# One more early area for the experts' weights, and a new order at the end of latent attention and in the router's loop

## Chip, core, metric

The kernel runs on one core of a Trainium2 chip. The metric is the device time of one execution in microseconds (us); a comparison takes the median of several executions.

## What is computed

Two blocks run one after the other on 256 tokens of 1024 features. The change touches the first one: per layer a mixer (latent attention in layer 0, a short convolution in layer 1) and a mixture of 32 experts.

```python
def _attend(q, k, v, scale): ...      # softmax(q k^T) v, 8 heads, keys of latents and context

x = x + g1 * (_attend(q_l, k_all, v_all, scale) @ w_o)         # layer 0: latent attention
f_lat = _modulate(x, norm_ffn_g[i], sh2, sc2)                   # both layers
g_prob = softmax(h @ w_group); e_logits = h @ w_expert          # the router
...
(silu(xb @ w_gate[e]) * (xb @ w_up[e])) @ w_down[e]             # each of 32 experts
x = x + g2 * y
```

The shifts, scales and gates (sh, sc, g) are products of two condition vectors with w_mod, 12 column steps of 512 per layer. The second block (a state-space mixer, a dilated attention, two gated feed-forward layers) is not touched.

## The kernel before

One program per engine is written out by hand in the order in which it runs; engines meet at counting semaphores, which each engine raises in its own order, so a wait for one result is also a wait for all that stands ahead of it on the engine that makes it. The stages are: latent attention (`Mla`, 0 to some 221 us), experts of layer 0 (`Moe`, to some 706), convolution (`Conv`, to some 793), experts of layer 1 (to some 1281), then the second block.

**Weights.** SyncE (SP) issues almost every weight transfer, in one queue and in program order. Six ring slots of 4096 values per partition hold them; a matrix of 2 MB takes a slot for its plain values and later the next one for its rounded high part. ScalarE writes the high part (`round_scalar`, L323, two halves; `round_piece_scalar`, L343, four quarters), VectorE the low part (`rest_vector`, L333; `rest_piece_vector`, L353). A product of high and low parts is three passes: high by high, high by low, low by high (`product3`, L820, matmuls on L830).

**Expert stages.** Each expert has six halves of 1 MB: gate 0, up 0, gate 1, up 1, down 0, down 1; half n belongs to expert n // 6, and there are 192 in a stage. `half_areas` (L100) gives each a place: the 12 halves of the ring slots and five areas more: IDLE (the idle context stream), ONCE and SQUARED (second halves of the two buffers that hold the last two w_mod steps), SPARE and SPARE + 1 (the normed tokens `A`, free once they have been turned to rows). Halves 0 to 16 go to a place that is free at the stage's start; ONCE is used once, and the other 16 areas are then reused in turn, so that from half 20 on half n waits until half n - 16 has been read. `fetch_halves` (L1587) issues them by `order`, SP waiting at each for its place. TensorE works x by x: gate and up (16 matmuls, L1665), add, gather, turn, down (8 matmuls, L1674).

**Router.** For each of two tiles of 128 tokens, eight matmuls over the feature tiles (L1706) make 36 logits; a matmul waits for its tile of shifted values from ScalarE (L1863). VectorE then chooses (L1955 to L2031), TensorE ranks (L1725 to L1727) and gathers the rows of the first team (L1751, L1755), then expert 0 begins.

**Latent attention.** Its weights are followed by 16 w_mod steps of later stages: four are summed on VectorE (`SummedSteps`, L531; raw step in slot 4 or 5, freed by VectorE), twelve are packed into one held bank on TensorE (`PackedSteps`, L602), one or two behind the scores of each head by the table `at_head` (L1067). When step 11 is done ScalarE copies the bank (L612), TensorE turns the rows (`turn_tensor`, L614) and VectorE closes (L634 to L644). Banks are handed out in turn: whoever takes one waits for the engine that emptied it last. Per head: scores (L1219, L1220), softmax (VectorE L1466 to L1473, ScalarE L1341), `turns` (L818, ScalarE copies on L1349), `values` (L1237, VectorE splits the result into high and low, L1478 and L1480). Then w_o, two chunks of four output tiles, three passes of 8 matmuls each (24 a tile); the first pass of the first tile needs the high part of all eight heads.

## Time and profile before

| | us |
|---|---|
| median of 3 runs (2102.72 to 2106.85) | 2105.34 |
| profiled execution, its own time | 2100.91 |
| span of its instructions | 2099.1 |
| TensorE busy | 2017.9 |
| VectorE busy | 1155.1 |
| ScalarE busy | 764.5 |
| granted TensorE clock, mean | 0.993 |

The span is what lies between the first and the last instruction of the profiled execution. TensorE's busy time covers pipelined matmuls whose ends are modelled, so 96% is not 96% of its peak. The page's slices of 52.5 us show the transfers at 419 to 424 GB/s through nearly all of both expert stages and at 121 to 204 GB/s in most of the second block.

### The profile page before, as it was taken

The page shows a single profiled execution, that of the slowest core. Times are in us where ns is not written, and L with a number is a line of the kernel's source. Part 1 is how long each engine was busy: PE and PEld are TensorE (multiplying, and loading weights), DVE is VectorE, ACT ScalarE, POOL GpSimd, SP SyncE. Part 2 cuts the span into 40 slices and gives each one's busy share as a digit, 9 for nine tenths or more (in the row PEclk, how much of TensorE's full clock was granted, in tenths as well). Part 3 has the DMA queues.
Part 4 walks back from the last instruction along what each step waited for, and adds up shares of the span by engine and source line. Part 5 has one row for each costly group of instructions (what it writes and reads, how often), then busy time and mean ns, then how long its engine had stood idle before and what let it go on. Part 6 is the DMA issues. An engine that isn't in the chain of part 4 may idle for free.

```text
span 2099.1 us, 30779 instructions
## 1 busy us (share of the span) xinstructions
PE 2017.9 (96%) x13002; PEld 1436.1 (68%) x13002; DVE 1155.1 (55%) x1936; ACT 764.5 (36%) x1191; POOL 203.4 (10%) x187
## 2 busy tenths in 40 slices
PE   6999999999998999999999989998999999999998
PEld 3856644444443896444444438987999999999998
DVE  3844533333222765333332328988699675778983
ACT  4333211111111542111111118867555454445552
POOL 0000000000000000000000000034145100003530
PEclk9999999999999999999999999999999999999999
DMA  9889899999999868999999995463555554435552
GB/s 357 301 292 352 355 423 423 423 423 423 424 423 419 312 248 339 423 424 423 422 424 424 422 397 204 162 202 121 161 167 175 201 173 121 128 111 172 170 182 92
DMA packets 211421, 621.08 MB, mean 296 GB/s; under 512 B 16272, under 2 KB 99536, under 8 KB 161872
## 3 DMA queue, kind: packets, MB, share of 16 engines
q1 hardware_dynamic: 207152, 613.58, 75.8%
q10 hardware_dynamic: 4128, 5.49, 0.8%
q8 instruction: 105, 1.72, 0.3%
q14 instruction: 36, 0.29, 0.0%
HBM read 617.95 MB, written 1.08 MB: 295 GB/s over the span
## 4 chain that ended last, share of the span: by engine, by line
PE 74%; DMA 18%; DVE 4%; ACT 2%; issue 1%; SPq 1%; POOL 0%; DVEq 0%; ACTq 0%
PE bank L830 34%; PE bank L1665 14%; DMA ring<-in_moe_w_up 11%; PE bank L1674 7%; PE bank L818 3%; DMA residual<-in_moe_w_up 2%; PE bank L1644 2%; PE bank L1681 2%; DMA normed<-in_moe_w_down 1%; DMA normed<-in_moe_w_up 1%; PE bank L602 1%; PE bank L888 1%; PE bank L1175 1%; PE bank L889 1%; DMA ring<-in_w_mod 1%; PE bank L894 1%
## 5 line engine op out<-in xcount | busy, mean ns | idle before, releaser
L830 PE MATMUL bank<-normed_rounded,ring_rounded 128*128 128x256 f32 x3424 | 415.1, 283 | 0.4 <-ACT normed_rounded L950 0.3
L830 PEld LDWEIGHTS bank<-normed_rounded,ring_rounded 128*128 128x128 f32 x3424 | 410.4, 189 | 2.6 <-ACT normed_rounded L950 1.3
L1665 PE MATMUL bank<-ring,arena 128*64 128x512 f32 x1536 | 349.8, 593 | 19.0 <-DMA ring<-in_moe_w_up 19.0
L338 DVE TENSOR_TENSOR ring_rounded<-ring,ring_rounded 128x2048 fp32r<-128x2048 f32 (+1 forms) x128 | 285.5, 2273 | 69.4 <-ACT ring_rounded L329 69.4
L830 PE MATMUL bank<-arena_rounded,ring_rounded 128*128 128x256 f32 (+1 forms) x2288 | 290.5, 286 | 3.8 <-DVE arena_rounded L1478 2.0
L830 PEld LDWEIGHTS bank<-arena_rounded,ring_rounded 128*128 128x128 f32 x2288 | 279.3, 189 | 7.7 <-DVE arena_rounded L1478 2.4
L1665 PEld LDWEIGHTS bank<-ring,arena 128*64 128x64 f32 x1536 | 114.6, 137 | 239.1 <-issue 237.3
L2086 DVE TENSOR_TENSOR arena<-arena,bank 64x512 f32<-64x512 f32 x64 | 43.5, 679 | 364.9 <-ACT arena L1883 364.9
L329 ACT ACTIVATE ring_rounded<-ring 128x2048 fp32r<-128x2048 f32 (+1 forms) x128 | 226.4, 1820 | 37.5 <-DMA ring<-in_ffn_w_down 32.0
L2079 DVE SCALAR_TENSOR_TENSOR arena_rounded<-bank,arena,arena_rounded 64x512 fp32r<-64x512 f32 x128 | 96.0, 750 | 226.2 <-ACT arena_rounded L1899 224.2
L1883 ACT ACTIVATE arena<-bank 64x512 f32<-64x512 f32 x64 | 38.2, 596 | 386.6 <-PE bank L1665 386.6
L1674 PE MATMUL bank<-ring,arena 128*64 128x512 f32 x768 | 175.3, 598 | 1.9 <-ACT arena L1890 1.9
L1899 ACT ACTIVATE arena_rounded<-bank,arena 64x512 fp32r<-64x512 f32 x128 | 87.5, 684 | 240.4 <-PE bank L1674 238.7
L818 PEld LDWEIGHTS bank<-mats_rounded,arena 128*128 128x128 f32 (+1 forms) x630 | 77.0, 171 | 80.0 <-issue 59.8
L1674 PEld LDWEIGHTS bank<-ring,arena 128*64 128x64 f32 x768 | 51.4, 136 | 91.3 <-issue 82.2
L1665 PE MATMUL bank<-normed,arena 128*64 128x512 f32 x240 | 107.6, 593 | 4.3 <-DMA residual<-in_moe_w_up 4.3
L818 PE MATMUL bank<-mats_rounded,arena 128*128 128x128 f32 (+1 forms) x630 | 106.0, 291 | 4.3 <-ACT arena L2797 3.0
L3252 DVE SCALAR_TENSOR_TENSOR arena<-arena,cols 128x256 f32<-128x256 f32 x176 | 93.6, 532 | 6.3
L1681 PE MATMUL bank<-arena_rounded 128*128 128x256 f32 x512 | 78.3, 295 | 1.1 <-DVE arena_rounded L2079 1.0
L1644 PE MATMUL bank<-arena_rounded 128*128 128x256 f32 x448 | 78.7, 299 | 0.0
L3274 POOL TENSOR_TENSOR arena<-arena 128x256 f32<-128x256 f32 x44 | 63.9, 1452 | 123.2 <-ACT arena L3192 123.2
L1681 PEld LDWEIGHTS bank<-arena_rounded 128*128 128x128 f32 x512 | 65.9, 190 | 3.5 <-issue 2.1
(319 smaller groups left out, 2458.9 us busy)
## 6 DMA issues: line engine op xcount, KB each, us to landing
ring<-in_moe_w_up SPq DMA_DIRECT2D x96, 1024.0 KB, 25.2
ring<-in_moe_w_gate SPq DMA_DIRECT2D x96, 1024.0 KB, 23.9
ring<-in_moe_w_down SPq DMA_DIRECT2D x96, 1024.0 KB, 23.8
ring<-in_ffn_w_up SPq DMA_DIRECT2D x44, 1024.0 KB, 6.7
ring<-in_w_mod SPq DMA_DIRECT2D x20, 2048.0 KB, 12.9
ring<-in_ssm_w_in SPq DMA_DIRECT2D x12, 2048.0 KB, 8.1
ring<-in_ffn_w_down SPq DMA_DIRECT2D x10, 2048.0 KB, 7.9
arena<-in_moe_w_gate SPq DMA_DIRECT2D x16, 1024.0 KB, 24.0
```

Source lines behind the costliest of these rows:

```text
L329: e.activation(ring.rounded[(self.number + 1) % RING][:, cols].bitcast(F32R), ring.slots[self.number % RING][:, cols], ACT.Copy).then_inc( ...
L338: e.tensor_tensor(ring.rounded[slot][:, cols].bitcast(F32R), ring.slots[slot][:, cols], ring.rounded[(self.number + 1) % RING][:, cols], A ...
L818: return e.transpose(out, in_, self.mats_rounded[0:rows, 0, 0:rows])
L830: end = e.matmul(out, lhs.bitcast(F32R), rhs.bitcast(F32R), start=start and n == 0 and k == 0, stop=stop and n == 2 and k == n_k - 1)
L1644: end = e.matmul(out, f[:, t, feats].bitcast(F32R), mine[:, t, hot].bitcast(F32R), start=t == 0 and f is self.f_high, stop=t == self.NT - ...
L1665: ends[i] = e.matmul(bank[rows, :], xt[:, n * KD // 2 + j, :], weights[:, j, :], start=n == 0 and j == 0, stop=n == 1 and j == KD // 2 - 1)
L1674: end = e.matmul(bank[n * cap:(n + 1) * cap, :], self.ht[x][:, k, :], weights[:, i, n * 512:(n + 1) * 512], start=k == 0, stop=k == KF - 1)
L1681: return e.matmul(self.acc(kk), y[:, kk * P:(kk + 1) * P].bitcast(F32R), back.bitcast(F32R), start=first and kk % 2 == 0, stop=last and kk ...
L1899: e.activation(self.y[x % 2][1][0:cap, n * BANK:(n + 1) * BANK].bitcast(F32R), banks.of(key, "y", x)[n * cap:(n + 1) * cap, :], ACT.Copy, ...
L2079: e.scalar_tensor_tensor(y[cap:2 * cap, cols].bitcast(F32R), bank[rows, :], self.slot_weight[x % 2][rows, :], y[0:cap, cols], ALU.mult, AL ...
L3252: e.scalar_tensor_tensor(buf, self.PB[:, s, j, q:q + T], w3[:, q:q + 1], buf, ALU.mult, ALU.add).then_inc(*dve.up())
L3274: e.tensor_tensor(self.H[:, m, :], self.acc[:, s, 0, :], self.acc[:, s, 1, :], ALU.mult).then_inc(*pool.up(key, "h", m))
```

## The change

1. The first half of the first of the two w_mod buffers, RESULTS, takes half 5 (down 1 of expert 0) at the stage's start. It lies where the experts' results are written later, so it is used once only. It waits for the turn of w_mod step 11 and stands third from the end of the early halves. Halves 6 to 17 move up by a place, and so does the place of every later half.
2. Latent attention, end: packed step 11 goes from head 6 to behind the values of head 6; the turned rows go behind the first output tile of w_o; the two roundings of w_o's first chunk go in quarters, two in head 6 and two behind head 7, with the last values between them on VectorE.
3. Latent attention, beginning, on VectorE: the root and scale of the queries' latents come ahead of the summed steps, which are cut in pieces of four tiles.
4. Router: the loop over the feature tiles is the outer one.

```diff
-    areas = dict(enumerate((IDLE, s[0], s[1], ONCE, s[2], s[3], *s[4:], SQUARED, SPARE, SPARE + 1)))
-    order = [n for n in areas if n != 3 and n < 15] + [3, 15, 16]
-    freed = [areas[n] for n in areas if n != 3]
+    areas = dict(enumerate((IDLE, s[0], s[1], ONCE, s[2], RESULTS, *s[3:], SQUARED, SPARE, SPARE + 1)))
+    order = [n for n in areas if n not in (3, 5) and n < 16] + [3, 16, 5, 17]
+    freed = [areas[n] for n in areas if n not in (3, 5)]
...
-        self.at_head = {0: (0, 1), 1: (2, 3), 2: (4,), 3: (5, 6), 4: (7, 8), 5: (9,), 6: (10, 11), 7: ()}
+        self.at_head = {0: (0, 1), 1: (2, 3), 2: (4,), 3: (5, 6), 4: (7, 8), 5: (9,), 6: (10,), 7: ()}
...
-            if h == MLA_HEADS - 1:
-                self.packed.turn_tensor(e, w)
             if h:
                 values(h - 1)
+        self.packed.step_tensor(e, w, 11)
         values(MLA_HEADS - 1)
...
-            if m:
+            if m == 0:
+                self.packed.turn_tensor(e, w)
+            else:
                 self.squares.tile_tensor(e, w, m - 1, False)
...
+            if h == MLA_HEADS - 2:
+                for q in (0, 1):
+                    self.w_o[0].round_piece_scalar(e, w, q)
             turned(h)
-            if h == MLA_HEADS - 2:
-                self.packed.rows_scalar(e, w)
-            if h >= MLA_HEADS - 2:
-                self.w_o[h - MLA_HEADS + 2].round_scalar(e, w)
+        for q in (2, 3):
+            self.w_o[0].round_piece_scalar(e, w, q)
+        self.packed.rows_scalar(e, w)
+        self.w_o[1].round_scalar(e, w)
...
-        self.summed.step_vector(e, w, 0)
         scaled(self.CQ, 4, SEQ, "cq", "g_q")
-        self.summed.step_vector(e, w, 1)
+        self.summed.step_vector(e, w, 0, range(0, 4))
         for m in range(2):
             w.wait_ge(*pe.at("ckv", m))
             e.tensor_copy(self.CKV[:, m, :], banks.of("ckv", m)[:, :]).then_inc(*dve.up("ckv", m))
+        self.summed.step_vector(e, w, 0, range(4, KD))
+        self.summed.step_vector(e, w, 1, range(0, 4))
         scaled(self.CKV, 2, T, "ckv", "g_kv")
+        self.summed.step_vector(e, w, 1, range(4, KD))
...
             if h == last:
-                self.w_o[0].rest_vector(e, w)
+                for q in (0, 1):
+                    self.w_o[0].rest_piece_vector(e, w, q)
...
+        values(last - 1)
+        for q in (2, 3):
+            self.w_o[0].rest_piece_vector(e, w, q)
+        values(last)
         self.packed.close_vector(e, w)
-        values(last - 1)
-        values(last)
         self.w_o[1].rest_vector(e, w)
...
+                        RESULTS: (self.results_area, (k.pe, ("mod turn", layer, 11)))}
...
-        for t in range(NT):
-            for i in range(KD):
-                w.wait_ge(*act.at(key, "x", i))
+        for i in range(KD):
+            w.wait_ge(*act.at(key, "x", i))
+            for t in range(NT):
```

TensorE at the end of latent attention, from packed step 10 on (L602, bank_2 is the held bank of the packed steps; L818 turns, L1237 values, L830 the first output tile), as a difference:

```order
 L602 MATMUL bank_2<-ring_4,arena 32x512 x8
-L602 MATMUL bank_2<-ring_5,arena 32x512 x8
 L818 MATMUL bank_4<-mats_rounded_55,arena 128x128 x4
...
-L818 MATMUL bank_1<-mats_rounded_55,rstd 128x128 x4
+L1237 MATMUL bank_1<-arena 128x256 x4
+L602 MATMUL bank_2<-ring_5,arena 32x512 x8
 L1237 MATMUL bank_2<-arena 128x256 x4
-L1237 MATMUL bank_3<-arena 128x256 x4
```

Step 11 (from ring_5) now stands between the values of heads 6 and 7, and head 7's values now go to bank_2, the very bank that ScalarE must first have copied; before, bank_2 took head 6's values, three groups after step 11.

SP's queue at the start of the first expert stage, before: the last early halves (arena is SQUARED, then ONCE; normed the two SPARE areas; residual IDLE, the first place that is reused).

```order
47 L426 DMA ring_5<-in_moe_w_gate 128x2048
48 L426 DMA ring_5<-in_moe_w_up 128x2048
49 L426 DMA arena<-in_moe_w_gate 128x2048
50 L426 DMA arena<-in_moe_w_up 128x2048
51 L426 DMA normed<-in_moe_w_up 128x2048
52 L426 DMA normed<-in_moe_w_down 128x2048
53 L426 DMA residual<-in_moe_w_down 128x2048
```

The same place of SP's queue in the changed kernel:

```order
50 L426 DMA ring_5<-in_moe_w_gate 128x2048
51 L426 DMA arena<-in_moe_w_up 128x2048 x2
52 L426 DMA normed<-in_moe_w_down 128x2048
53 L426 DMA arena<-in_moe_w_down 128x2048
54 L426 DMA normed<-in_moe_w_down 128x2048
55 L426 DMA residual<-in_moe_w_gate 128x2048
```

Between the two normed halves stands one more into arena (RESULTS, half 5), and the first reused place takes half 18 instead of 17. The other edits leave the number of transfers and matmuls as it was.

## Rows read from the trace of the kernel before

**Rows 1.** The page, chain that ended last: shares of the span by engine.
```profile
PE 74%; DMA 18%; DVE 4%; ACT 2%; issue 1%; SPq 1%; POOL 0%; DVEq 0%; ACTq 0%
```

**Rows 2.** Chain in order of time, whole kernel: start us, us, what.
```profile
175.72 1.03 PE bank L818 x8
176.75 1.73 PE bank L1237 x8
181.91 3.57 PE bank L602 x32
197.42 22.18 PE bank L830 x185
268.69 6.87 PE bank L1665 x32
282.26 6.87 PE bank L1665 x32
504.89 26.26 DMA residual<-in_moe_w_up
1059.66 30.56 DMA ring<-in_moe_w_up
```

**Rows 3.** Timeline, latent attention's end: start us, us, engine, line; [idle before <- releaser].
```profile
187.14 0.60 ACT L612 ACTIVATE rstd<-bank 128x512 f32<-128x512 f32 x1
189.58 4.50 DVE L338 TENSOR_TENSOR ring_rounded<-ring,ring_rounded 128x2048 fp32r<-128x2048 f32 x2 [5.41 <-ACT ring_rounded L329]
192.37 1.99 PE L1237 MATMUL bank<-arena 128*128 128x256 f32 x8 [1.09 <-ACT arena L1349]
194.95 3.72 ACT L329 ACTIVATE ring_rounded<-ring 128x2048 fp32r<-128x2048 f32 x2 [2.63 <-DMA ring<-in_mla_w_o]
196.63 0.39 PE L830 MATMUL bank<-arena_rounded,ring_rounded 128*128 128x256 f32 x1 [1.56 <-DVE arena_rounded L1478]
```

**Rows 4.** Timeline, router of layer 0, then of layer 1.
```profile
224.16 3.31 ACT L1863 ACTIVATE normed<-normed,mod 128x256 f32<-128x256 f32 x8 [2.42 <-DVE normed L1933]
224.82 4.90 PE L1706 MATMUL bank<-arena,normed 128*128 128x36 f32 x32
796.27 5.70 PE L1706 MATMUL bank<-arena,normed 128*128 128x36 f32 x32
```

**Rows 5.** Timeline of SP: halves 22 and 23 of layer 0, then of layer 1.
```profile
258.57 0.80 SPq L426 DMA_DIRECT2D ring<-in_moe_w_down  x2
830.98 0.80 SPq L426 DMA_DIRECT2D ring<-in_moe_w_down  x2
```

**Rows 6.** Issues, last column us to landing: halves 17 and 22 (layer 0), 22 (layer 1).
```profile
residual<-in_moe_w_down SPq DMA_DIRECT2D x1, 1024.0 KB, 5.1
ring<-in_moe_w_down SPq DMA_DIRECT2D x1, 1024.0 KB, 5.3
ring<-in_moe_w_down SPq DMA_DIRECT2D x1, 1024.0 KB, 7.5
```

**Rows 7.** Stretches: window, us, clock, share and GB/s of the transfers.
```profile
241.00:246.00 5.00, 1.00 0.05 20
260.00:500.00 240.00, 1.00 1.01 423
```

**Rows 8.** Stretches with TensorE busy (x), clock, transfers: where the clock was low.
```profile
230.14:233.55 3.41, 3.41 (x19) 0.50 1.01 418
800.17:807.00 6.83, 6.83 (x34) 0.50 1.01 426
```

**Rows 9.** Timeline, beginning of latent attention.
```profile
83.52 0.42 DVE L1433 TENSOR_TENSOR rstd<-bank,arena 128x256 f32<-128x256 f32 x1
90.63 4.48 DVE L338 TENSOR_TENSOR ring_rounded<-ring,ring_rounded 128x2048 fp32r<-128x2048 f32 x2
97.25 1.75 PE L830 MATMUL bank<-ring_rounded,arena_rounded 128*128 128x512 f32 x6
103.64 0.48 DVE L528 TENSOR_SCALAR arena<-ring,silu_cond 128x512 f32<-128x512 f32 x1
```

More of the change, by code:

```diff
@@ L93, in row_layout @@
     return out, at
-SPARE, SQUARED, IDLE, ONCE = 2 * RING, 2 * RING + 2, 2 * RING + 3, 2 * RING + 4
-AREAS = 2 * RING + 5
+SPARE, SQUARED, IDLE, ONCE, RESULTS = 2 * RING, 2 * RING + 2, 2 * RING + 3, 2 * RING + 4, 2 * RING + 5
+AREAS = 2 * RING + 6
 def half_areas(slots):
     s = [2 * slot + n for slot in slots for n in range(2)]
-    areas = dict(enumerate((IDLE, s[0], s[1], ONCE, s[2], s[3], *s[4:], SQUARED, SPARE, SPARE + 1)))
-    order = [n for n in areas if n != 3 and n < 15] + [3, 15, 16]
-    freed = [areas[n] for n in areas if n != 3]
+    areas = dict(enumerate((IDLE, s[0], s[1], ONCE, s[2], RESULTS, *s[3:], SQUARED, SPARE, SPARE + 1)))
+    order = [n for n in areas if n not in (3, 5) and n < 16] + [3, 16, 5, 17]
+    freed = [areas[n] for n in areas if n not in (3, 5)]
     for n in range(len(areas), 6 * EXPERTS):
@@ L1559, in __init__ @@
         self.squared_area, self.once_area = (view[:, HALF:] for view in held)
+        self.results_area = held[0][:, 0:HALF]
         mod_rows = [plain[:, 0:BANK] for plain, _ in self.y]
@@ L1584, in open_areas @@
                         IDLE: (k_flat(k.idle), None if layer else (k.dve, ("mla x", "value", KD - 1, 1))),
-                        ONCE: (self.once_area, (k.pe, ("mod row", layer, 11)))}
+                        ONCE: (self.once_area, (k.pe, ("mod row", layer, 11))),
+                        RESULTS: (self.results_area, (k.pe, ("mod turn", layer, 11)))}
     def fetch_halves(self, e, w, first, end):
@@ L1702, in tensor @@
         w.wait_ge(*self.router.at("router"))
-        for t in range(NT):
-            for i in range(KD):
-                w.wait_ge(*act.at(key, "x", i))
+        for i in range(KD):
+            w.wait_ge(*act.at(key, "x", i))
+            for t in range(NT):
                 end = e.matmul(bank[:, t * n_log:(t + 1) * n_log], k.A[:, i, t * P:(t + 1) * P], self.W[:, i, :],
-                               start=i == 0, stop=i == KD - 1)
+                               start=(i, t) == (0, 0), stop=(i, t) == (KD - 1, NT - 1))
         end.then_inc(*pe.up(key, "logits"))
```

## Prediction

> **What bounds the kernel now.** I read the page's chain first: TensorE holds 74% of it and transfers 18% [rows 1]. The chain in order of time shows where the transfers are: from 505 us in the first expert stage and from 1060 us in the second, to the end of each, pieces of 26 us and more of transfer alternate with short pieces of TensorE [rows 2]. There TensorE has eaten its lead and waits for weights. So an expert stage ends when its last half lands. The transfers run at 423 GB/s from 260 us on [rows 7]: 1,048,576 bytes by 423 GB/s is 2.48 us a half, 14.9 us an expert. The end of a stage is therefore the landing of some early half plus 2.48 us for each one behind it, as long as none of these waits for its place. What I look for is the last early half that waits, and what it waits for. Outside the expert stages, and at their heads, the chain is TensorE with short pieces of VectorE and ScalarE.
>
> **The early area.** Before, all 17 early halves have landed at some 241 us, and from 241 to 246 us the transfers stand almost still at 20 GB/s [rows 7]: half 17 must wait until expert 0 has read half 0. The change puts one more half into that pause. Does the stage end 2.48 us sooner for it? Only if no later half waits for a place. Both versions reuse 16 areas in turn, so from half 22 on half n waits for half n - 16 in both. Half 22 waits for half 6, which is read in expert 1's first gate matmuls, and is issued at 258.57 us [rows 5]; it lands 5.3 us after that, while half 17, issued into an idle queue, lands after 5.1 us [rows 6]. So half 22 has a slack of 0.2 us: even with one transfer less ahead of it, it lands at most 0.2 us sooner. What was gained in the pause at 241 us comes back as a pause before half 22. From there TensorE frees a half every 2.26 us (from one expert's gate matmuls at 268.69 us to the next one's at 282.26 are 13.57 us, by six) [rows 2], faster than they are carried, so nothing later waits. I take 0.15 us in layer 0. In layer 1 half 22 is issued at 830.98 us and lands 7.5 us later [rows 5, 6]; against 5.1 us that is a slack of 2.4 us, because the transfers between lost time. How much of this loss stays when one half less is ahead the trace doesn't show; bounds 0 and 2.4 us, and I take 0.9 us, on the side of layer 0, whose structure is the same.
>
> The Trainium skill (DMA: Bandwidth & Descriptors, Rules for kernel authors) advises to issue a transfer early, compute, and wait late. By it alone the added half would bring its whole 2.48 us in each stage; the rows on half 22 speak against that, and the first rival is that case.
>
> The half in RESULTS costs nothing itself: it waits for the turn of w_mod step 11, which ends in the same run of turns as the rows that free the SPARE areas, within 2 us, while the transfers have a backlog until 241 us; it is read some 10 us after that by expert 0's down matmuls. The one half queued behind it has the same cover.
>
> **The end of latent attention.** TensorE's chain from packed step 10 at 181.91 us to the eighth product of w_o, the start of the unbroken run at 197.42 us [rows 2], is 15.51 us. In it TensorE is idle 1.09 us before head 7's values (ScalarE's copies stood behind the whole rounding of w_o's first chunk, two halves in 3.72 us by the like row of the second chunk) and 1.56 us before the seventh product (VectorE's values stood behind the low part, 4.50 us from 189.58) [rows 3], and 0.4 us more before the eighth. After: step 10, 3.57 / 2 = 1.79; turns of head 6, 1.03; values of head 5, 1.73; turns of head 7, 1.03; values of head 6, 1.73; step 11, 1.79 [rows 2]; together 9.10. Then a **new wait**: head 7's values take the bank of the packed steps, which ScalarE must copy, 0.60 us [rows 3], with some 0.17 us for the two signals: 0.77. The values then take 1.73 us [rows 2]. VectorE needs some 0.8 us from their last matmul for head 7's high part, seven products are done in the meantime, 0.9 us. Sum 12.5 us. The turn of the packed rows, 0.45 us, now lies inside the run behind. Gain 15.5 - 12.5 - 0.45 = 2.55; I take 2.6 us, since a first value matmul behind a wait ends its group a little sooner than the row's mean. Bounds: 3.7 us of standstill removed less the turn's work unmoved and no new wait (3.4), and 1.0 us if ScalarE's quarters (1.0 us each by the 3.72 us of two halves) hold up head 6's values as well.
>
> What hides the rest: w_o's second chunk is rounded when it lands, at 195 us as before [rows 3], since its transfer starts behind step 10 as before; its low part is done at some 203 us, and TensorE comes to it at 207 us instead of 211. The slack falls from 8 to 4 us.
>
> **The beginning of latent attention.** VectorE does four tiles of a summed step after the root of the compressed keys, about 3.1 us: the rotations start at 86.6 instead of 83.5 us [rows 9], and after waits that it no longer has the low part of w_ukv ends at 96.8 instead of 95.1 us. TensorE comes to that product at 97.25 and needs the low part 0.9 us later [rows 9]. Slack 1.4 us: zero; without this cover it would cost up to 1.7 us. SP waits until VectorE has ended the second summed step, at some 86.5 us, and with it stand the fourth summed step, the first expert half and packed step 0: 5 MB, 12.4 us at 423 GB/s, landed by some 102 us. The first of them to be used, the fourth summed step, is wanted by VectorE at 103.64 us [rows 9], and 1.7 us later after the change: zero again, with a cover of 10 us, as it is the first to land.
>
> **The router.** Before, tile 0's eight matmuls follow ScalarE's values, one in 0.41 us (3.31 by 8), and tile 1's eight come behind them: 4.90 us for 32 passes from 224.82 us on [rows 4]. With the feature tiles outside, both matmuls of a feature go in the wait: four passes of 0.11 to 0.13 us, 0.47 us, 3.9 us for all with the end of the last. VectorE's choice starts 0.95 us sooner, and it is what the ranks wait for, so 0.95 us in layer 0. In layer 1 the clock is 0.50 from 800.17 to 807.00 us [rows 8], and the last passes and the turns behind them lie in it: the logits take 5.70 us [rows 4], after the change 3.9. VectorE would gain 1.8 us, but at the low clock the turns and the warming matmuls end last, and TensorE gains what work it has pulled forward: I take 1.1 us, bounds 0.9 and 1.8.
>
> **Sum.** 2.6 + 0.95 + 0.15 + 1.1 + 0.9 = 5.7 us. Each of the terms moves the trigger of half 22, and with it the end of a stage, one to one; the convolution and the second block only shift. Against the profiled execution's own 2100.91 us that is 2095.2 us; the median of the runs is 2105.34, 4.4 us above it, and I take the difference from the median: **2099.6 us**.
>
> **Rivals.**
> First, the early half brings its whole time in both stages: 4.95 us instead of 1.05, a gain of 9.6 us, 2095.7 us. For it: the pause at 241 us is real. Against it: the 0.2 us of half 22. Chance 0.12.
> Second, the low clock falls elsewhere. It was 0.50 on the row turns in both stages [rows 8], beside VectorE's choice in layer 0. The changed order moves these heads by 2.6 and more us; if the low stretch comes to lie on the gathers and expert 0 in one stage, it costs half of 6.83, 3.4 us: 2103.0 us. Chance 0.14.
> Third, the standstill at latent attention's end is only moved (to the bank of the packed steps, or to ScalarE's quarters), gain 1.0 there and 4.1 in all: 2101.2 us. Chance 0.12. That the edits do nothing at all would need the router's loop to be idle too, which the 32 passes exclude.
> Fourth, slower than before: the same clock, but longer. Its place is the head of the expert stages, where a low clock halves the speed of the gathers and the gate matmuls on which half 22 waits; it decides from 5.7 + 4.2 = 9.9 us lost on, that is 19.8 us at 0.50, three stretches like the longer one where there were two. Four of them on the path, 13.7 us lost, give 2113.3 us. Nothing in the trace shows more than two at these places. Chance 0.06.
>
> **How the numbers follow.** The forecast has 0.56, its own range 2096.5 to 2102.0. The range of the whole takes in the first rival and the second: 2094.5 to 2104.0 us, with the spread of the runs, some 2 us to each side of the median. About 0.2%, 4.2 us, is what a measurement of this kernel can tell from no change. The forecast lies 1.5 us beyond that line: of its 0.56 I count 0.52 as faster, with the first rival's 0.12 that is 0.64; the same 0.30 (the second and third rival, and 0.04 of the forecast); slower 0.06.
>
> **What would show it.** Right: half 22 is issued some 4 us earlier in layer 0 and lands 5.1 to 5.3 us later, with a new pause of over 2 us before it; TensorE waits 0.6 to 0.8 us for ScalarE before head 7's values and nowhere else between the scores and the end of w_o; the logits take 3.9 us. Wrong: half 22 landing 2 us sooner against its issue in layer 0; a wait at w_ukv's low part; a low clock on the gathers.

## The result, and the profile after

| | runs | median us | lowest to highest |
|---|---|---|---|
| before | 5 | 2105.34 | 2102.72 to 2106.85 |
| changed | 5 | 2095.66 | 2092.92 to 2096.08 |

The ratio on record is 0.9947, with the 95% interval 0.9932 to 0.9962; it is an estimate of its own and not the quotient of the two medians, which is 0.9954. The kernel gained 9.7 us by the medians, and 11.2 us by the ratio, where 5.7 had been forecast: the direction is right, the size is not. Two copies of the changed kernel, run later beside the kernel before, gave 0.9954 (0.9940 to 0.9968) and 0.9948 (0.9934 to 0.9961). All three intervals end below the forecast's 0.9973, so the gain is real and it is larger than forecast.

The profiled execution of the changed kernel took 2092.92 us with a span of 2091.1. Its chain, the shares by engine:

```profile
PE 73%; DMA 16%; DVE 6%; ACT 4%; SPq 1%; issue 1%; POOL 0%; DVEq 0%; ACTq 0%
```

Against [rows 1] the transfers have lost two points. The chain in order of time (start us, us, what), the rows that answer to [rows 2]:

```profile
186.34 1.90 PE bank L602 x16
188.26 0.61 ACT rstd L612
188.92 1.99 PE bank L1237 x8
190.91 2.84 PE bank L830 x24
194.19 19.89 PE bank L830 x168
...
219.35 4.14 PE bank L1717 x32
...
498.68 26.25 DMA normed<-in_moe_w_up
```

The last packed step (x16) now stands alone, ScalarE's copy of the packed bank lies on the chain, and head 7's values follow it. The logits of layer 0 take 4.20 us in the timeline below (4.14 in the chain) instead of 4.90. The transfers take over the chain at 498.7 us instead of 504.9, 6.2 us sooner. Timeline rows of TensorE for the wait at the bank and for both routers:

```profile
188.92 1.99 PE L1237 MATMUL bank<-arena 128*128 128x256 f32 x8 [0.72 <-ACT rstd L612]
219.28 4.20 PE L1717 MATMUL bank<-arena,normed 128*128 128x36 f32 x32
789.95 3.76 PE L1717 MATMUL bank<-arena,normed 128*128 128x36 f32 x32
```

And SP's issues of halves 22 and 23 in both layers, with the landing of half 22 (last column, us from the issue), the rows that answer to [rows 5] and [rows 6]:

```profile
252.35 0.81 SPq L426 DMA_DIRECT2D ring<-in_moe_w_down  x2
...
822.82 0.80 SPq L426 DMA_DIRECT2D ring<-in_moe_w_down  x2
...
ring<-in_moe_w_down SPq DMA_DIRECT2D x1, 1024.0 KB, 5.1
```

Half 22 lands 5.1 us behind its issue in both layers, as forecast; before it was 5.3 and 7.5. The pause of [rows 7] at 241 us is filled, and a smaller one stands before half 22 (window, us, busy us of TensorE, of its weight loads, of VectorE, ScalarE and GpSimd with the number of instructions, clock, share and GB/s of the transfers):

```profile
241.00:246.00 5.00, 4.62 (x28) 2.65 (x26) 3.66 (x13) 0.98 (x2) 0.00 (x0) 1.00 1.00 418
247.00:252.00 5.00, 5.00 (x26) 1.72 (x24) 1.50 (x2) 1.37 (x2) 0.00 (x0) 1.00 0.82 308
260.00:500.00 240.00, 240.00 (x1234) 107.30 (x1230) 74.76 (x146) 41.39 (x70) 0.00 (x0) 1.00 1.01 423
```

Most of the signs that the forecast named are there: half 22 lands 5.1 us behind its issue, TensorE waits 0.72 us before head 7's values and nowhere else up to the end of w_o, and nothing waits for the low part of w_ukv. Three are off in size. Half 22 of layer 0 is issued 6.2 us earlier, not some 4. In layer 0 it lands 4.18 us behind half 21, a pause of 1.7 us and not of over 2 (in layer 1 5.64 us, a pause of 3.2). The logits take 4.20 us, not 3.9, with the clock at 0.50 from 222.4 us on, and 3.76 us at full clock in layer 1.

Laid side by side, the two profiles also differ by 2.8 us already at the low product of w_dq, 50.2 us before and 47.4 after, where no code differs, and this lead still stands at packed step 0 (120.2 and 117.4). The clock stood at 0.50 for 10.2 us of the start in the one and for 3.4 us in the other:

```profile
32.20:35.60 3.40, 3.19 (x16) 0.59 (x16) 0.00 (x0) 1.06 (x1) 0.00 (x0) 0.50 1.06 388
39.00:45.80 6.80, 6.17 (x29) 6.20 (x30) 6.80 (x13) 4.76 (x10) 0.00 (x0) 0.50 1.14 323
...
38.10:41.50 3.40, 3.40 (x16) 3.40 (x17) 3.40 (x6) 2.38 (x5) 0.00 (x0) 0.50 1.18 306
```

The first two rows are of before, the last of the changed kernel. A first reading is that 2.8 us of the 8.0 by which the spans differ are luck, and the rest is the forecast. The experiments show that this reading is wrong.

### The profile page after: what moved, and what is told of

Read it like the earlier page. It is cut to its first block, busy times and chain, and to the rows that moved or that the text cites. A ratio compares the mean times of both kernels' runs of the same rounds, so it can differ in the third digit from the quotient of the medians.

```text
span 2091.1 us, 30783 instructions
## 1 busy us (share of the span) xinstructions
PE 2009.8 (96%) x13002; PEld 1431.0 (68%) x13002; DVE 1155.1 (55%) x1938; ACT 765.8 (37%) x1193; POOL 203.4 (10%) x187
## 4 chain that ended last, share of the span: by engine, by line
PE 73%; DMA 16%; DVE 6%; ACT 4%; SPq 1%; issue 1%; POOL 0%; DVEq 0%; ACTq 0%
PE bank L830 33%; PE bank L1676 15%; DMA ring<-in_moe_w_up 9%; PE bank L1685 7%; PE bank L818 3%; DMA normed<-in_moe_w_up 3%; PE bank L1655 2%; PE bank L1692 2%; DMA arena<-in_moe_w_down 1%; DMA arena<-in_moe_w_up 1%; PE bank L602 1%; PE bank L1175 1%; PE bank L888 1%; PE bank L3430 1%; PE bank L889 1%; DVE residual L2991 1%
## 5 line engine op out<-in xcount | busy, mean ns | idle before, releaser
L1676 PE MATMUL bank<-ring,arena 128*64 128x512 f32 x1552 | 406.2, 593 | 18.5 <-DMA ring<-in_moe_w_up 16.3
L830 PE MATMUL bank<-normed_rounded,ring_rounded 128*128 128x256 f32 x3424 | 415.2, 283 | 0.4 <-ACT normed_rounded L950 0.3
L830 PEld LDWEIGHTS bank<-normed_rounded,ring_rounded 128*128 128x128 f32 x3424 | 410.3, 189 | 2.8 <-ACT normed_rounded L950 1.3
L338 DVE TENSOR_TENSOR ring_rounded<-ring,ring_rounded 128x2048 fp32r<-128x2048 f32 (+2 forms) x126 | 281.0, 2273 | 63.5 <-ACT ring_rounded L329 63.5
L1676 PEld LDWEIGHTS bank<-ring,arena 128*64 128x64 f32 x1552 | 130.5, 137 | 243.0 <-issue 241.5
L830 PE MATMUL bank<-arena_rounded,ring_rounded 128*128 128x256 f32 (+1 forms) x2288 | 290.3, 286 | 1.9 <-ACT arena L3226 1.6
L830 PEld LDWEIGHTS bank<-arena_rounded,ring_rounded 128*128 128x128 f32 x2288 | 279.2, 189 | 5.3 <-ACT arena L3226 1.9
L329 ACT ACTIVATE ring_rounded<-ring 128x2048 fp32r<-128x2048 f32 (+2 forms) x126 | 222.8, 1819 | 37.1 <-DMA ring<-in_ffn_w_down 31.8
L1685 PE MATMUL bank<-ring,arena 128*64 128x512 f32 x752 | 173.3, 598 | 2.5 <-ACT arena L1901 1.4
L818 PEld LDWEIGHTS bank<-mats_rounded,arena 128*128 128x128 f32 (+1 forms) x630 | 75.5, 169 | 79.7 <-issue 59.8
L1685 PEld LDWEIGHTS bank<-ring,arena 128*64 128x64 f32 x752 | 50.4, 136 | 89.5 <-issue 79.9
L818 PE MATMUL bank<-mats_rounded,arena 128*128 128x128 f32 (+1 forms) x630 | 104.6, 287 | 4.7 <-ACT arena L2808 3.0
L356 DVE TENSOR_TENSOR ring_rounded<-ring,ring_rounded 128x1024 fp32r<-128x1024 f32 x52 | 64.6, 1264 | 14.5 <-ACT ring_rounded L348 13.7
```

The lines of the kernel that those rows point to most:

```text
L329: e.activation(ring.rounded[(self.number + 1) % RING][:, cols].bitcast(F32R), ring.slots[self.number % RING][:, cols], ACT.Copy).then_inc( ...
L338: e.tensor_tensor(ring.rounded[slot][:, cols].bitcast(F32R), ring.slots[slot][:, cols], ring.rounded[(self.number + 1) % RING][:, cols], A ...
L356: e.tensor_tensor(ring.rounded[slot][:, cols].bitcast(F32R), ring.slots[slot][:, cols], ring.rounded[(self.number + 1) % RING][:, cols], A ...
L818: return e.transpose(out, in_, self.mats_rounded[0:rows, 0, 0:rows])
L830: end = e.matmul(out, lhs.bitcast(F32R), rhs.bitcast(F32R), start=start and n == 0 and k == 0, stop=stop and n == 2 and k == n_k - 1)
L1676: ends[i] = e.matmul(bank[rows, :], xt[:, n * KD // 2 + j, :], weights[:, j, :], start=n == 0 and j == 0, stop=n == 1 and j == KD // 2 - 1)
```

## The experiments

The change has four parts that can be made one by one: the early area, the end of latent attention, its beginning, and the router. Each profile is cut into stretches, so that a part is read where it stands and the clock elsewhere does not blur it: from w_uq's first product on the compressed queries (L1175) to packed step 0; from there to the first pass of the logits of layer 0; from there to the issue of half 22; from there to the landing of the stage's last half (half 191); and the same of layer 1.

### Each part alone on the kernel before

These four share 35 runs of the kernel before, median 2106.60 us.

**The early area alone.**

```diff
-AREAS = 2 * RING + 5
+AREAS = 2 * RING + 6
...
-    areas = dict(enumerate((IDLE, s[0], s[1], ONCE, s[2], s[3], *s[4:], SQUARED, SPARE, SPARE + 1)))
+    areas = dict(enumerate((IDLE, s[0], s[1], ONCE, s[2], RESULTS, *s[3:], SQUARED, SPARE, SPARE + 1)))
...
```

> The kernel before with only the seventeenth reused area (the early half more), both expert stages. Theory A, the forecast's, corrected by the profile after: half 22 waits for half 6 in both stages, so layer 0 gains 0.2 us and layer 1 at most the 2.4 us by which half 22 lagged its issue; TensorE's triggers are not moved, half 22 is issued at 258.6 and 831.0 us as before, give or take the clock, and lands 5.1 us behind its issue. Gain 0.2 to 2.6 us in all: about 2104. Rival B, the half brings its whole 2.48 us in both stages: gain 5.0 us, about 2100.4.

2105.29 us, ratio 0.9995 (0.9984 to 1.0006). That is 1.3 us by the medians, 1.0 by the ratio and 3.4 at the interval's end, and no change is not excluded. Half 22 lands 5.2 and 5.4 us behind its issue. The first rival's 5 us are excluded.

**The end of latent attention alone.**

```diff
-            if h == MLA_HEADS - 1:
-                self.packed.turn_tensor(e, w)
             if h:
                 values(h - 1)
+        self.packed.step_tensor(e, w, 11)
         values(MLA_HEADS - 1)
...
```

(with the pieces of w_o on ScalarE and VectorE as in the change)

> The kernel before with only the new order at the end of latent attention. Theory A: 2.6 to 2.8 us less between the last scores and the logits of layer 0, the same 2.7 us at every half from 22 on in both stages and at the end of the program; TensorE waits 0.6 to 0.8 us before head 7's values. About 2102.6. Rival: the 2.8 us seen in the changed kernel are a clock effect or need the other parts too: then under 1 us, and the logits of layer 0 start within 1 us of where they did against the last scores.

2102.26 us, ratio 0.9985 (0.9976 to 0.9994). Packed step 0 to the logits takes 101.88 us, before it was 104.60: 2.7 us. The whole kernel is 4.3 us faster by the medians and 3.2 by the ratio, so these 2.7 us arrive at the end.

**The router's loops alone.**

```diff
-        for t in range(NT):
-            for i in range(KD):
-                w.wait_ge(*act.at(key, "x", i))
+        for i in range(KD):
+            w.wait_ge(*act.at(key, "x", i))
+            for t in range(NT):
...
```

> The kernel before with only the router's loops turned, both stages. Theory A: the 32 passes take 4.1 to 4.2 us instead of 4.9 in layer 0, a gain of 0.7; in layer 1, where the full clock makes it also 0.7 and a low one up to 1.8, a gain of 0.7 to 1.8. In all 1.4 to 2.5 us, about 2103.4. Rival C: in layer 1 most of the 1.8 us seen in the changed kernel is the clock stretch that was on the logits before and is not now; then a profile of this kernel with full clock there shows the logits in 4.1 us and the time to the gathers as in layer 0, and one with a low clock there shows less than 1 us gained.

2104.25 us, ratio 0.9984 (0.9973 to 0.9996), 2.4 us by the medians and 3.4 by the ratio. The profile has 6.8 us at half clock at 228 us, so layer 0 shows little (33.59 us from the logits to half 22 against 33.75). Layer 1 shows 34.00 against 34.71, with the logits at full clock in 3.76 us: 0.7 us, where the changed kernel's own profile shows 1.8 (32.87). So rival C is right that a part of those 1.8 us was the clock.

**The beginning of latent attention alone.**

```diff
-        self.summed.step_vector(e, w, 0)
         scaled(self.CQ, 4, SEQ, "cq", "g_q")
-        self.summed.step_vector(e, w, 1)
+        self.summed.step_vector(e, w, 0, range(0, 4))
         for m in range(2):
             w.wait_ge(*pe.at("ckv", m))
             e.tensor_copy(self.CKV[:, m, :], banks.of("ckv", m)[:, :]).then_inc(*dve.up("ckv", m))
+        self.summed.step_vector(e, w, 0, range(4, KD))
+        self.summed.step_vector(e, w, 1, range(0, 4))
...
```

> The kernel before with only the new order at the beginning of latent attention (two tiles of compressed keys between the halves of the summed steps). Theory A: 0; rotations some 3 us later, packed step 0 and all behind it where they were, 2105.3 give or take 1. Rival D: the 2.8 us that the changed kernel is ahead at packed step 0 (117.5 instead of 120.2 us) come from this part and not from the clock before 50 us: then packed step 0 is 2.8 us sooner against the low product of w_dq, and the time 2102.5.

2103.99 us, ratio 0.9990 (0.9980 to 0.9999): 2.6 us by the medians and 2.1 by the ratio, between the two and nearer to rival D's 2.8. The profiles of this set say why. Here are VectorE's rows in the one with the early area alone, whose start was fast, and whose code up to 190 us is that of before:

```profile
60.05 0.49 DVE L528 TENSOR_SCALAR arena<-ring,silu_cond 128x512 f32<-128x512 f32 x1 [2.30 <-DMA ring<-in_w_mod]
65.97 1.75 DVE L927 RECIPROCAL rstd<-rstd 128x256 f32<-128x256 f32 x1
...
69.34 0.48 DVE L528 TENSOR_SCALAR arena<-ring,silu_cond 128x512 f32<-128x512 f32 x1
...
75.25 1.28 DVE L1424 COPY arena<-bank 128x512 f32<-128x512 f32 x2
```

VectorE waits 2.30 us for the transfer of the first summed step, then does that whole step, the root, the second whole step, and only at 75.25 us the copy of the compressed keys, from which the root of the keys, and with it TensorE, goes on. TensorE had its first product on the queries at 69.65 us, 2.9 us sooner than in the profile of before, and starts packed step 0 at 120.93, 0.7 us later than there: a lead of 2.9 us is gone. In the profile of before the copy stands at 74.34 us, with the beginning alone at 70.26, and there the stretch is 47.64 us:

```profile
74.34 1.28 DVE L1424 COPY arena<-bank 128x512 f32<-128x512 f32 x2
...
70.26 1.28 DVE L1423 COPY arena<-bank 128x512 f32<-128x512 f32 x2
```

So a theory E: in the old order VectorE's chain hangs on a transfer and not on TensorE's clock, and sets a floor of 120.2 to 120.9 us under packed step 0. The profile that the forecast was made from lay on this floor without losing by it, because its start was slow. The floor moves with VectorE's first summed step: where that starts at 60.0 us packed step 0 comes at 120.85 to 120.93 us (three profiles), where it starts at 59.4 at 120.24 and 120.29 (two).

### All parts but one

The three below and a copy of the changed kernel share 9 runs of the kernel before, median 2104.43 us. In each, the named part is as before.

**All but the early area.**

```diff
-    areas = dict(enumerate((IDLE, s[0], s[1], ONCE, s[2], RESULTS, *s[3:], SQUARED, SPARE, SPARE + 1)))
+    areas = dict(enumerate((IDLE, s[0], s[1], ONCE, s[2], s[3], *s[4:], SQUARED, SPARE, SPARE + 1)))
...
```

> The changed kernel without the early half (sixteen reused areas, as before), all else changed. Theory A: half 22 is issued as in the changed kernel against the logits; it lands 5.2 to 8 us behind its issue instead of 5.1, since a transfer behind it in the queue can no longer be caught up, and some 1 us in all is lost against the changed kernel: about 1 us slower than the copy of the changed kernel sent with it. Rival B: 5 us slower.

2096.64 us, against 2097.09 of the copy: no difference that the runs can tell. The profile shows half 22 landing 6.9 and 7.1 us behind its issue. From the issue of half 22 to the last landing it is 427.83 us in layer 0 (changed kernel 427.57 and 427.96) and 429.41 in layer 1 (427.30 and 427.17).

**All but the beginning.**

```diff
+        self.summed.step_vector(e, w, 0)
         scaled(self.CQ, 4, SEQ, "cq", "g_q")
-        self.summed.step_vector(e, w, 0, range(0, 4))
+        self.summed.step_vector(e, w, 1)
...
-        self.summed.step_vector(e, w, 0, range(4, KD))
-        self.summed.step_vector(e, w, 1, range(0, 4))
...
```

> The changed kernel with the beginning of latent attention in the order of before. Theory E, formed on the runs of single parts: in the order of before VectorE's chain from the landing of the first summed step (59.1 to 60.0 us) sets the root of the compressed keys at 76.9 to 77.6 us, whatever TensorE's clock was; a TensorE that is early loses its lead there. Then packed step 0 starts at 120.0 to 121.0 us in every profile, even where w_dq's low product starts at 47 us, and the median is 1 to 2.5 us above the copy of the changed kernel. The forecast's theory (this part is worth 0): the lead at w_dq passes through, and the medians are within 0.5 us.

2097.55 us, 0.5 above the copy by the medians and 1.5 by the means. The profile decides. TensorE's first product on the queries and packed step 0, timeline rows:

```profile
69.65 3.62 PE L1175 MATMUL bank<-arena,ring 128*128 128x256 f32 x16
...
120.85 1.92 PE L602 MATMUL bank<-ring,arena 128*32 128x512 f32 x16
```

51.20 us, where every kernel with the new order has 47.63, also those with as fast a start. This is theory E's number.

**The changed kernel again.**

> The changed kernel itself once more, beside the three others and the kernel before, for the sum of the parts and the spread. If the parts add up as single runs showed them (areas 1.0, end 3.2, router 3.4, beginning 2.1 us, each within 2 us): 9.7 us below the kernel before. By the forecast's sum: 5.7 us below. Packed step 0 should follow w_dq's low product by 70 us with any clock; half 22 lands 5.1 to 5.4 us behind its issue in both stages.

2097.09 us. Packed step 0 at 119.14, 47.63 us behind the first product on the queries.

**The last packed step one place earlier**, on the changed kernel:

```diff
+            if h == MLA_HEADS - 1:
+                self.packed.step_tensor(e, w, 11)
             if h:
                 values(h - 1)
-        self.packed.step_tensor(e, w, 11)
```

> The changed kernel with the last packed step one place earlier, ahead of head 6's values instead of behind them, so that ScalarE's copy of the packed bank lies beside these values. Theory A, that the wait for the bank costs what it shows (0.72 us of idle TensorE before head 7's values): the wait goes, the eighth product of w_o starts 0.6 to 0.7 us sooner against packed step 10, and the time is 0.7 us below the copy of the changed kernel. Rival: VectorE's or ScalarE's work takes the place of the wait (VectorE gets head 6's values 1.8 us later): then the first products of w_o wait instead, and nothing is gained.

2095.16 us, 1.9 below the copy run beside it by the medians, but within the spread of the copies (2095.66 to 2097.68). The profile decides: packed step 0 to the logits takes 102.34 us, 0.5 more than in the changed kernel. The rival was right:

```profile
186.20 3.72 PE L1237 MATMUL bank<-arena 128*128 128x256 f32 x16
189.57 1.18 PE L830 MATMUL bank<-arena_rounded,ring_rounded 128*128 128x256 f32 x7
191.78 0.39 PE L830 MATMUL bank<-arena_rounded,ring_rounded 128*128 128x256 f32 x1 [1.03 <-DVE arena_rounded L1485]
...
188.24 0.42 DVE L1485 CAST arena_rounded<-bank 128x256 fp32r<-128x256 f32 x1 [3.62 <-PE bank L1237]
...
189.04 2.35 DVE L356 TENSOR_TENSOR ring_rounded<-ring,ring_rounded 128x1024 fp32r<-128x1024 f32 x2
191.30 0.42 DVE L1485 CAST arena_rounded<-bank 128x256 fp32r<-128x256 f32 x1
```

The wait for the bank is gone (both heads' values run through, x16), but VectorE idles 3.62 us for head 6's values and then does 2.35 us of w_o's low parts ahead of head 7's, and the eighth product waits 1.03 us.

### The router undone, a mended step 11, and copies

These share 15 runs of the kernel before, median 2107.09 us.

**All but the router.**

```diff
-        for i in range(KD):
-            w.wait_ge(*act.at(key, "x", i))
-            for t in range(NT):
+        for t in range(NT):
+            for i in range(KD):
+                w.wait_ge(*act.at(key, "x", i))
...
```

> The changed kernel with the router's loops of before, all else changed. By the profiles so far the turned loops save 0.7 us in layer 0 and 0.9 in layer 1 where the clock does the same: 1.6 us slower than the copy of the changed kernel sent with it, and half 22 of layer 0 issued 33.7 us behind the logits' first pass instead of 32.9 to 33.1. If the 3.4 us that the router's part alone seemed to bring were all its own, 3.4 us slower.

2099.36 us, 1.7 above the copy of the changed kernel run beside it (2097.68). Logits to half 22: 34.98 and 34.73 us, in the copy 33.60 and 34.14. In both, the clock stood at 0.50 for 6.8 us on or behind the logits of layer 0, here on more of the passes (6.11 us for the 32).

**The kernel before again.**

> The kernel before itself once more, for a second profile and the clocks of its runs beside those of the changed kernel on one chip. Theory E: packed step 0 starts at 120.0 to 121.0 us, 47.6 us behind the first product on the compressed queries if that is at 72.5 us, more if it is sooner. Half 22 lands 5.2 to 8 us behind its issue. On the clock: if the changed kernel's mean of 0.994 against 0.992 before is chance, the two copies show no difference; if it belongs to the change, 0.001 to 0.002 again.

2106.08 us, median of 11. Its span is 2104.2, 5.1 us longer than that of the profile of before. VectorE's first summed step (with its wait) and the copy of the compressed keys, TensorE's first product on the queries and packed step 0, then the stretch at 198 us:

```profile
60.02 0.49 DVE L528 TENSOR_SCALAR arena<-ring,silu_cond 128x512 f32<-128x512 f32 x1 [2.31 <-DMA ring<-in_w_mod]
...
75.22 1.28 DVE L1424 COPY arena<-bank 128x512 f32<-128x512 f32 x2
...
69.54 3.69 PE L1175 MATMUL bank<-arena,ring 128*128 128x256 f32 x16
...
120.91 1.92 PE L602 MATMUL bank<-ring,arena 128*32 128x512 f32 x16
...
198.00:201.40 3.40, 3.28 (x15) 3.29 (x16) 3.37 (x4) 3.00 (x3) 0.00 (x0) 0.51 0.91 193
```

E again: 51.37 us. And something new: a stretch at half clock right behind the standstills, which costs 1.4 us (106.02 us from packed step 0 to the logits, not 104.60).

**The changed kernel a third time.**

> The changed kernel once more, beside the kernel before. By the parts as the profiles show them (end of latent attention 2.7, beginning 1.7 on average, router 1.6, areas 1.4): 7.4 us below before; by the medians so far 7.3 to 9.7. By the forecast's sum 5.7.

2097.68 us, span 2095.9. Between this profile and the one of before run beside it the spans differ by 8.3 us, although this one's start is the slower by 2.0: the beginning 3.74, the end of latent attention 4.14, router to half 22 0.2 and 0.6, from half 22 on -0.6 and 2.5.

**Step 11 earlier and VectorE's low parts earlier**, on the changed kernel:

```diff
-        values(last - 1)
         for q in (2, 3):
             self.w_o[0].rest_piece_vector(e, w, q)
+        values(last - 1)
         values(last)
```

> As the run with the last packed step one place earlier, and on VectorE the low parts of the second half of w_o's first chunk (two pieces, 2.35 us) ahead of head 6's values instead of behind them, into the 3.6 us in which VectorE stood idle there. Theory: the wait for the bank stays gone and the one for VectorE's high part of head 7 (1.03 us) goes as well: the logits start 101.1 us behind packed step 0 instead of 101.9 and 102.3, and the time is 0.7 us below the copy of the changed kernel. Rival: ScalarE's high part of the last piece comes too late for VectorE, so that head 6's values wait and at most 0.3 us is gained.

2095.62 us, ratio 0.9942 (0.9928 to 0.9956) to before, 2.1 below the copy by the medians, 1.1 by the means. TensorE's rows have no wait left:

```profile
187.32 1.93 PE L602 MATMUL bank<-ring,arena 128*32 128x512 f32 x16
189.18 3.72 PE L1237 MATMUL bank<-arena 128*128 128x256 f32 x16
192.55 1.29 PE L830 MATMUL bank<-arena_rounded,ring_rounded 128*128 128x256 f32 x8
```

101.05 us from packed step 0 to the logits instead of 101.87: 0.8 us better by the profile. That is less than the runs can tell, so that it beats the changed kernel is likely and not shown by the times.

### Does the stretch at 198 us belong to the old order?

What was open: by then it had been in two of five profiles of the old order at the end of latent attention, in none of nine of the new. The three below share 12 runs of before, median 2106.04 us.

**All but the end of latent attention.**

```diff
+            if h == MLA_HEADS - 1:
+                self.packed.turn_tensor(e, w)
             if h:
                 values(h - 1)
-        self.packed.step_tensor(e, w, 11)
         values(MLA_HEADS - 1)
...
```

> The changed kernel with the end of latent attention in the order of before, all else changed. From packed step 0 to the logits of layer 0 the new order took 101.9 us in every profile, the old one 104.6 us in three and 106.0 in two; these two had a stretch at half clock at 198 us, just behind the standstills, and a start with only 3.4 us at half clock. Theory F: the old order's standstills bring that stretch where the start was fast, and the new order avoids it; then this profile shows 106.0 us if w_uq's first product on the compressed queries starts at 69.5 to 70 us, and 104.6 us if it starts at 71.4 us or later. Rival: the stretch at 198 us is chance and as likely with any start. Median 2.7 to 4.2 us above the changed kernel's (2095.7 to 2097.7), about 2100.2.

2100.24 us, ratio 0.9970 (0.9959 to 0.9980); no copy of the changed kernel was run beside it, the others lie at 2095.66 to 2097.68. Its start was slow (first product on the queries at 72.92 us) and the stretch took 104.59, as theory F says.

**The beginning alone, and the kernel before, once more each** (the edit as above; none):

> The kernel before with only the new order at the beginning of latent attention, a second profile. Theory E: packed step 0 is 47.63 us behind the first product on the compressed queries, whatever the start. Theory F: 106.0 us from there to the logits if that product starts before 70.1 us, else 104.6.

> The kernel before, a third profile. Theory E: packed step 0 at 120.2 to 120.9 us whatever the start, so 51.3 us behind the first product on the compressed queries where that is at 69.6. Theory F as in the other two runs.

One execution of each. With the beginning alone (2102.83 us): a fast start, 47.63 us to packed step 0, then 106.10 us. The kernel before, 2105.79 us: 49.28 and 106.11 us, with the first product on the queries at 70.97, between the two values that theory F names. Both have the stretch:

```profile
195.20:198.60 3.40, 3.40 (x18) 3.40 (x18) 3.40 (x2) 2.01 (x3) 0.00 (x0) 0.52 0.87 126
...
198.20:201.60 3.40, 3.40 (x20) 3.40 (x19) 3.40 (x2) 1.91 (x3) 0.00 (x0) 0.57 0.84 107
```

Sorted by when the clock first fell at the start, all 17 profiles agree. Where it fell first at 37 to 38 us, all four profiles of the old order have the stretch behind the standstills, and none of the four of the new. Where it fell first at 31 to 33 us, none of the nine has it, four of the old order among them. So in these profiles the stretch came only with both, the standstills and such a start. This way of sorting was found afterwards, on the same profiles; theory F as it stood names no value for a product at 70.97 us. What TensorE did ahead of it: in the copy of before it was busy for 3.08 of the 6 us from 192 on, in the changed kernel for 5.28 of the 6 us from 188 on. In the first profile of before it was busy for 3.09 of the same 6 us (191.3 on there), and the clock did not fall: the standstills alone do not bring the stretch.

```profile
192.00:198.00 6.00, 3.08 (x15) 2.48 (x15) 5.76 (x14) 3.22 (x5) 0.00 (x0) 0.99 1.04 386
...
191.30:197.30 6.00, 3.09 (x15) 2.48 (x15) 5.76 (x14) 3.37 (x5) 0.00 (x0) 1.00 1.05 385
...
188.00:194.00 6.00, 5.28 (x41) 4.88 (x37) 2.38 (x4) 2.87 (x3) 0.00 (x0) 1.00 1.05 387
```

## Why the prediction was right in direction and short in size

The stretches of the 17 profiles, mean us with the part as before and with the new one (the two kernels with step 11 elsewhere are left out of the second row):

| part and stretch | old | new | gain | forecast |
|---|---|---|---|---|
| beginning: queries to packed step 0 | 49.62 (7 profiles) | 47.63 (10) | 2.0 | 0 |
| end: packed step 0 to logits | 105.33 (8) | 101.87 (7) | 3.5 | 2.6 |
| router 0: logits to half 22 | 34.27 (8) | 33.52 (9) | 0.7 | 0.95 |
| area 0: half 22 to last landing | 427.85 (8) | 427.67 (9) | 0.2 | 0.15 |
| router 1 | 35.04 (8) | 33.77 (9) | 1.3 | 1.1 |
| area 1 | 428.32 (8) | 427.27 (9) | 1.05 | 0.9 |
| sum | | | 8.7 | 5.7 |

The convolution and the second block are not in the table; they took 109.9 to 110.3 and 840.0 to 842.3 us in the 17 profiles, on average 110.1 and 841.0 in the three of before and 110.1 and 841.5 in the three of the changed kernel.

**The area and the router** came out as forecast, 1.25 us for the one and 2.0 for the other (forecast 1.05 and 2.05). The reason given for the area held: half 22 waits for half 6 and cannot land sooner than 5.1 us behind its issue. One premise did not. The forecast read a slack of 0.2 us in layer 0 from one landing; over eight profiles with the old areas half 22 landed 5.3 to 7.9 us behind its issue in layer 0, over nine with the new ones 5.1 to 5.3. So the early half does bring half 22 forward by 1.5 us on average, and not by 0.2. But from the landing of half 22 to the last landing the profiles with the larger lag lose less, so that 0.2 is again the right net number. The traces show where: single landings that come over 0.3 us late add up behind half 22 of layer 0 to 4.0 and 4.1 us in the two old profiles in which half 22 lagged 5.3 and 5.4 us, to 2.4 to 3.0 in the six in which it lagged 6.0 to 7.9, and to 3.4 to 4.5 in the nine new ones. What makes a landing late is not found; the forecast was right there by luck as much as by reason.

**The end of latent attention** gave 2.74 us where no stretch at half clock was in it (104.60 to 101.87), against 2.55 worked out and 2.6 taken, with the new wait at 0.72 us for 0.77. The term of the sum that was mis-sized is the clock in it: in four of the eight old profiles the standstills were followed by a stretch at half clock of 1.4 to 1.5 us cost. The forecast had this clock at the head of the expert stages only, and as a risk only.

**The beginning** is the step that failed. The forecast asked what the new order delays (the rotations, the low part of w_ukv, SP's issues) and found cover for all of it, and the cover held: 47.6 us in ten of ten profiles. So it put the term at 0; measured it is 2.0 us on average, 0 to 3.7. It did not ask what the new order brings forward. The copies of the compressed keys moved up by some 4 us on VectorE, and in the profile at hand that was worth nothing, because TensorE, slow at the start, was as late as they were. So it was in one more profile of the old order; in the other five it is worth 1.3 to 3.7 us. In the order of before the stretch goes with the time that the clock stood at 0.50 in the first 50 us: 47.63 us with 10.2 (two profiles), 48.92 and 49.28 with 6.8, 51.20 to 51.37 with 3.4 (three); with the new order it is 47.63 or 47.64 with all three. The mean of 2.0 thus hangs on which starts the seven profiles happened to have. The missing row is the one of the copy (before, at 74.34 us), beside the question how far TensorE is from waiting for it.

**The step from one profile to the median** failed with it. The forecast carried over the 4.4 us by which the profiled execution (2100.91) lay below the median, as if what made it short were common to both kernels. Of 88 other runs of the kernel before, 2 were as short. It was so short in part because the things that the change removes happened to cost nothing in it: nothing lost at the floor of the start and no stretch at 198 us. The copy of before (span 2104.2, about its median) has both: it is 0.7 us later at packed step 0 although its start was faster by 3.0, and 1.4 us more at the logits; the rest of its 5.1 us lies behind half 22 of layer 1 (1.8) and in the second block (1.7; the clock stands at 0.50 there for 3.4 us each at 1447 and 1468 us, where the first profile has it full), less 0.5 between. So 2.1 us of the 5.1 are costs that the change removes, and the other 3.0 are not. The 2.8 us at the start, which looked like luck in favour of the changed kernel, are such a thing as well: the clock gave them, but the old order would have lost them.

**The rivals.** The first (2.48 us a stage for the early half) would have given 2095.7 us, very near the measured median, and is refuted all the same: 1.0 us alone (0.9984 to 1.0006), and nothing told apart when it is undone. The second, the low clock on other work, did not cost what it said: at the heads of the two expert stages the three profiles of before have 6.8 to 10.2 us at 0.50 and those of the changed kernel 3.4 to 10.2. Among the nine profiles with the new loops the stretch from the logits to half 22 of layer 0 is longer by 1.4 us at most for it (34.29 against 32.86), and the slowest of the changed kernel's 15 runs, 2098.40 us, lies below the fastest of before, 2100.60. The third and the fourth did not happen.

**What stays open.** The means of all runs, 88 of before and 15 of the changed kernel, differ by 10.3 us (give or take 1.1), the parts explain 8.7. Part by part, each alone on the kernel before, the ratios give 1.0, 3.2, 3.4 and 2.1 us, 9.7 in all, each with some 2 us to either side. The three profiled executions of before lie on average 2.1 us below the mean of its runs, those of the changed kernel at it, so the rest is in runs that no profile shows; it is put to no place.

The Trainium skill (TensorE: Matmul & The Clock Gate, Part 1: The HAM clock gate) says that the number of slow matmuls at a kernel's start varies from run to run. The traces agree: the three profiles of the kernel before have 10.2, 3.4 and 6.8 us at 0.50 in the first 50 us.

## What to carry to other kernels

Before a sum is made from one profile, see where its run lies among the runs: an unusually short one has hidden some of the costs, and these may be the very ones that the change removes. Of a step that is moved, ask not only what comes later but what comes sooner, and how much the profile would have to shift (a clock, a landing) until the sooner one is what ends the wait; a chain that hangs on a transfer and one that hangs on TensorE trade places as the clock varies. A filled pause in a queue is worth what the next issue behind it can still be late, not the size of the transfer.

## What the runs showed of the hardware

- With the queue full, 1 MB halves land 2.48 us apart, but in 33 of the 34 expert stages traced one to three of the halves from 23 on land 3.3 to 4.0 us behind the one before: 28, 104 and 190 in layer 0 of before and of the changed kernel, 46 and 125 in two others; in layer 1 of before half 119, in its copy 23, 100 and 187. All landings that come over 0.3 us late add up to 2.0 to 4.6 us a stage, in either order, and no cause was found.
- The clock at the start and the clock 160 us later went together: a first fall at 37 to 38 us and standstills at 193 to 198 us came with a stretch at half clock there in four of four profiles, the same standstills with a first fall at 31 to 33 us in none of four. What ties the two is not shown.
- The clock can fall behind short pauses with work between them: 1.09, 1.57 and 0.41 us idle, 3.08 us busy in 6, stood ahead of the stretch at 198 us in the copy of before. With the same pauses (1.09, 1.56 and 0.40 us, 3.09 busy in 6) the clock stayed at full in the first profile of before.
